# Attention with one auxiliary PSUM bank, four score banks and a lag of four units

### What does this kernel compute?

```python
for i in range(s // Q_BLOCK):
    lo, hi = i * Q_BLOCK, (i + 1) * Q_BLOCK
    logits = (jnp.einsum('bhqd,bhkd->bhqk', q[:, :, lo:hi], k[:, :, :hi]).astype(jnp.float32) * scale
              + cum[:, :, lo:hi, None] - cum[:, :, None, :hi])
    logits = jnp.where(s_pos[None, :] <= t_pos[:, None], logits, -jnp.inf)
    p = jax.nn.softmax(logits, axis=-1)
    outs.append(jnp.einsum('bhqk,bhkd->bhqd', p.astype(v.dtype), v[:, :, :hi]))
```

### What does the change do?

The two auxiliary banks become one, so that TensorE waits for item m-1 to have been read, and no longer for m-2. The bank that comes free is a fourth score bank. The lag between scores and values goes from three to four units, and the tiles `p`, `p_hi` and `p_lo` go from 3, 4 and 3 buffers to 4, 5 and 4.

```diff
-LAG = 3
-ST, PH, PL = 3, 4, 3
+LAG = 4
+ST, PH, PL = 4, 5, 4
...
-        aux = [bank(f"aux{i}") for i in range(2)]
+        aux = [bank("aux")]
...
                 def do_aux(item):
                     kind, *what = item
                     m = AUX_INDEX[item]
-                    b = aux[m % 2]
-                    done(pe, aux_used, m - 2)
+                    b = aux[0]
+                    done(pe, aux_used, m - 1)
...
                 def do_aux(item):
                     kind, *what = item
                     m = AUX_INDEX[item]
-                    b = aux[m % 2]
+                    b = aux[0]
```

### What does the profiler show before the change?

The page is one execution under the profiler, slowest core; times in us unless marked ns, Lnnn a source line. Parts: engine busy times, 40 slices in busy tenths (PEclk is TensorE's granted clock), DMA queues, the critical chain, the costliest instruction groups (busy, mean ns, idle before and its releaser), DMA issues. The chain is left out here.

```text
span 1836.4 us, 23058 instructions
## 1 busy us (share of the span) xinstructions
PE 1646.7 (90%) x8226; PEld 1276.4 (70%) x8226; DVE 971.2 (53%) x1450; ACT 592.5 (32%) x1033; POOL 762.9 (42%) x642
## 2 busy tenths in 40 slices
PE   7898989898989999599459999989999999969986
PEld 5787878787878888488336666666666666657765
DVE  7465666566287674001155555565656655444544
ACT  0322232323101112011016556655565665620000
POOL 2225252525322110111117666757776766712222
PEclk9999999999999999799759999999999999989998
DMA  5124333333843333322552425242644432054332
GB/s 221 66 81 121 93 117 102 109 110 98 117 126 129 116 120 80 106 69 75 137 152 78 116 81 150 81 124 72 172 114 111 122 87 70 24 186 137 118 122 103
DMA packets 182845, 202.50 MB, mean 110 GB/s; under 512 B 45300, under 2 KB 129012, under 8 KB 179572
## 3 DMA queue, kind: packets, MB, share of 16 engines
q1 hardware_dynamic: 182740, 201.14, 38.4%
HBM read 125.89 MB, written 75.20 MB: 110 GB/s over the span
## 5 line engine op out<-in xcount | busy, mean ns | idle before, releaser
L496 PE MATMUL bank<-x_hi,w_hi 128*128 128x512 f32 x992 | 397.6, 401 | 27.6 <-POOL w_lo L523 21.8
L1335 POOL TENSOR_TENSOR m_p_lo<-m_p,m_p_hi 128x512 fp32r<-128x512 f32 (+1 forms) x320 | 366.9, 1164 | 84.5 <-ACT m_p_hi L1291 81.4
L496 PE MATMUL bank<-x_hi,w_lo 128*128 128x512 f32 x992 | 389.7, 393 | 0.0
L496 PE MATMUL bank<-x_lo,w_hi 128*128 128x512 f32 x992 | 389.3, 392 | 0.0
L1289 ACT ACTIVATE m_p<-m_st,m_fcol 128x512 f32<-128x512 f32 (+1 forms) x320 | 203.2, 635 | 261.5 <-PE m_st L1185 135.3
L1396 DVE TENSOR_REDUCE m_maxima<-m_aux 128x1 f32<-128x512 f32 (+2 forms) x320 | 197.4, 622 | 129.5 <-PE m_aux L1156 78.6
L521 POOL CAST w_hi<-w_raw 128x1024 fp32r<-128x1024 f32 x33 | 36.7, 1111 | 506.9 <-DMA w_raw<-in_w 488.2
L496 PEld LDWEIGHTS bank<-x_hi,w_hi 128*128 128x128 f32 x992 | 188.9, 190 | 65.6 <-POOL w_lo L523 22.6
L496 PEld LDWEIGHTS bank<-x_hi,w_lo 128*128 128x128 f32 x992 | 187.9, 189 | 40.3
L496 PEld LDWEIGHTS bank<-x_lo,w_hi 128*128 128x128 f32 x992 | 188.6, 190 | 36.8
L1291 ACT ACTIVATE m_p_hi<-m_st,m_fcol 128x512 fp32r<-128x512 f32 (+1 forms) x320 | 201.3, 629 | 0.0
(11 more groups left out here) (194 smaller groups left out, 2534.0 us busy)
## 6 DMA issues: line engine op xcount, KB each, us to landing
w_raw<-in_w SPq DMA_DIRECT2D x33, 512.0 KB, 4.0
dram_feat<-ring SPq DMA_DIRECT2D x48, 256.0 KB, 2.4
arena<-in_xT SPq DMA_DIRECT2D x8, 1024.0 KB, 5.7
arena<-dram_gates SPq DMA_DIRECT2D x32, 256.0 KB, 4.7
m_K<-dram_k_hi SPq DMA_DIRECT2D x16, 512.0 KB, 7.9
m_Q<-dram_q_hi SPq DMA_DIRECT2D x64, 128.0 KB, 3.6
o_y<-dram_mixT SPq DMA_DIRECT2D x16, 512.0 KB, 4.9
o_x<-in_x SPq DMA_DIRECT2D x16, 512.0 KB, 5.4
```

Source lines behind the costliest of these rows:

```text
L496: mm = pe.matmul(banks[bank_of(s)][:], w[:, i % 2, k * P:(k + 1) * P], x[:, k, b * BLOCK:(b + 1) * BLOCK], start=(k == 0 and n == 0), stop ...
L1335: pool.tensor_tensor(p_lo[(s - 1) % PL][:, off:], p[(s - 1) % PL][:, off:], p_hi[(s - 1) % PH][:, off:].bitcast(F32), ALU.subtract).then_i ...
```

### How long did it take before?

| what | us |
| --- | --- |
| median of three runs | 1844.44 |
| profiled execution, its own time | 1838.18 |
| span of that execution | 1836.4 |
| TensorE busy in the span | 1646.7 (90%) |
| VectorE / ScalarE / GpSimd busy | 971.2 / 592.5 / 762.9 |
| TensorE busy in 1100 to 1200 us / 1200 to 1300 us | 96.31 / 91.09 |
| TensorE busy in 1300 to 1400 us / 1400 to 1500 us | 96.94 / 93.83 |
| VectorE reads a `sum` (L1413), median of 32 | 0.183 |
| TensorE waits at L1245 (16 times) | 26.7 |
| TensorE's maxima (L1156) wait for VectorE's queue (L1388), 13 times | 7.1 |
| TensorE's `row` (L1162) waits for GpSimd, 5 times | 5.1 |

### What was expected?

The prediction took TensorE to bound the attention stage, above 90% busy; pauses of 118 us, less perhaps 25 absorbed, put 93 us on 1,838 to 1,844. It forecast 1,935 us, 8 times in 10 between 1,895 and 1,980.

### What happened to the run time?

New time over old: 1.0876, so slower.

The kernel became slower: 2004.88 us (median of four runs, 1997.25 to 2007.35) against 1840.81 us for the kernel before in four runs, a ratio of 1.0876 with a 95% interval of 1.0818 to 1.0933. The forecast of slower holds, but the time lies 25 us above the top of the range. The profiled execution took 2007.35 us, with a span of 2005.6 us.

The account below looks back on a forecast made before the run.

Parts of the forecast that it names:

- The forecast of slower: Whole kernel: slower by over 1%, given a chance of 94%.
- The bound, and the lag: Attention stage: TensorE sets the pace, above 90% busy; fourth score bank and longer lag buy next to nothing.
- The pauses: TensorE stops for VectorE's read between auxiliary items standing in a row in 95 slots; with smaller terms, 118 us.
- absorption: Waits already there, at the recurrence and the auxiliary items, absorb perhaps 25 us of the 118.
- behind row items: Slots with several auxiliary items: 29 pauses with a row at 0.9 us, 27 us.
- behind scale items: Slots with several auxiliary items: 30 pauses with a scale product at 1.0 us, 30 us.
- behind sums: Slots with several auxiliary items: 30 pauses with a sum, read only 0.18 us, at 0.5 us, 15 us.
- behind values: Slots with several auxiliary items: 12 pauses with values, two reads of 0.69 us, at 1.7 us, 20 us.
- the 26 items in front and the short slots: Items ahead of the first unit, 14 us; about 100 short diagonal slots at 0.1 us or so, 12 us.
- The start: Ahead of the first unit: 26 items, 20 of them maxima, go from about 0.7 to 1.4 us each, 14 us.
- The step that failed: Whole kernel: pauses of 118 us less perhaps 25 absorbed add 93 us to 1,838 to 1,844.
- The other side: Pauses fall in TensorE's existing waits, four units of lag absorb the rest: about 1,835 us; within 1%: 4%.

### Why was the prediction right in direction and too low in size?

**Main cause.** Auxiliary items are the small products that VectorE reads out of an auxiliary bank: maxima, rows, sums, scales and transposed values. With one such bank TensorE, which sets the pace of the attention stage, must stop after an auxiliary item until VectorE has read it, wherever another item stands next to it. It stood still for 90.1 us more over the span. With these pauses its granted clock in the stage went down from 0.98 to 0.90, and the same 8226 matmuls kept it busy for 79.1 us longer: by estimates from the trace, some 60 us by the clock, and some 16 us because the end of a matmul ahead of a pause is no longer hidden under the next one. Idle and busy time make up the whole growth of the span, 169.2 us. With the bank change alone the kernel took 2003.01 us, as the full change did (2004.88).

**The bound, and the lag.** The prediction said that TensorE sets the pace and that the fourth score bank and the lag of four buy next to nothing, since no score or value matmul had waited. That was right: with a lag of four and both auxiliary banks kept, the kernel took 1848.49 us against 1851.45, and with one auxiliary bank, the fourth score bank and the lag together brought nothing that shows (2004.88 us with them, 2003.01 without).

**The pauses.** The prediction priced them item by item from the reads of 0.68 and 0.69 us, at 118 us in all, 93 after absorption. By releaser the trace of the changed kernel shows 29.0 us behind row items (27 predicted, though 29 rows at 0.9 us make 26), 26.1 behind scale items (30), 9.9 + 2.8 = 12.7 behind sums (15) and 15.9 + 4.7 = 20.6 behind values (20). The maxima among themselves waited for 19.4 us, 11.6 of it ahead of the first scores; 26 were predicted for the 26 items in front and the short slots. The recurrence's wait shrank from 26.7 to 15.4 us, so 11 us were absorbed there, less than the 25 allowed. The growth of 90.1 us in idle time answers to the sum of 93.

**The start.** First scores came 21.1 us later (974.6 against 953.5), where 14 had been put down for the 26 items ahead of them. Of this, 3.4 us lie ahead of the first of these items (905.0 against 901.6 us), so the items took 17.7 us more. From the first maximum to the first scores, 22 maxima and rows took 34.8 us instead of 21.4, or 1.58 us each instead of 0.97; the prediction had 1.4 instead of 0.7. The clock there is 0.50 in both kernels.

**The step that failed.** The sum, 93 us on 1,838 to 1,844, left out a term. It took each matmul at its duration before the change and the pauses as the only loss, and did not ask what the pauses would do to the clock. The pauses are short, 0.9 us on average behind a row or scale item and 2.1 us at most, but in the 804 us of the stage there were 132 waits where there had been 35, and the clock did not stay up through them: TensorE was busy at the lower level for 148.6 us instead of 19.4. When small matmuls were put into these pauses in the kernel with the bank change alone, the granted clock of the stage was back at 0.98, the first score matmuls were busy for 136.8 us, as before the change (136.1) and not as after it (146.6), and the kernel fell from 2003.01 to 1963.09 us with 641 instructions more. The missing term is the 79.1 us of busy time, most of it clock; 93 + 79 on 1,838 would have been 2,010, against 2007.35 of the profiled execution.

**The other side.** The way to no change, pauses absorbed by the recurrence's waits and by the lag, was real for 11 us only, the amount by which the recurrence's own wait shrank. A longer lag gives ScalarE and GpSimd time, and the pauses wait for VectorE's reads, on which the lag has no hold.

### What carries over to other kernels?

Before a PSUM bank is taken from one use and given to another, look at which matmuls wait for their bank to be read and which have no idle time before them: here the bank went from a use that kept VectorE's reads hidden to one that had waited for nothing. Where TensorE is the bound, a new pause must be priced twice, once for its length and once for what it does to the matmuls around it, their clock above all; here the second came to nearly as much as the first (79 against 90 us). Small items that each need a read by another engine should alternate between banks, above all where several stand side by side in the order of TensorE.

### What did the runs show of the hardware?

Work that nobody needs made the kernel faster: 641 matmuls of 128x256 in bf16 in the pauses saved 40 us, as the granted clock of the stage rose to 0.98 (it was 0.90 in the changed kernel, and 0.88 in the profile of the kernel with the bank change alone). They were busy for 88.5 us, and the other matmuls became shorter.

A pause costs more than its idle time even where the clock stays up: a matmul of 512 columns is recorded for 0.40 us while the next one starts 0.23 us after it, so some 0.17 us more lie bare at each pause.

Not every pause is followed by the lower level. Behind one of 0.90 us matmuls of 512 columns still started 0.24 us apart; behind one of 1.64 us in the same kernel, 25 us later, they came to start 0.43 us apart.

Idle time and clock do not go in a fixed ratio: the stage of the changed kernel had 75 us more idle and 75 us more busy time than before, the stage of the kernel with one bank for the maxima and one for the other items 16 and 38. Small shifts in the clock also go with the scatter between runs of one kernel: the kernel before took 1832.5 us in the run with a mean clock of 0.955 and 1858.52 us in one with 0.942.
